# Complex products of an SSM setup, and the rotation after its scan, issued on GpSimd instead of VectorE

**Trace summary.** One profiled execution on the slowest core, in us unless ns is written; L12 is line 12 of the kernel. 1 busy time (PEld: TensorE's weight loads), 2 busy tenths in 40 slices (PEclk: granted clock), 3 DMA queues, 4 the chain that ended last, 5 costly groups with the idle time before them and its releaser, 6 DMA issues.

```text
span 8571.0 us, 111123 instructions; the slowest of 8 cores (8542.4 to 8571.0 us)
## 1 busy us (share of the span) xinstructions
PE 6391.0 (75%) x38868; PEld 3263.7 (38%) x38868; DVE 3455.6 (40%) x5268; ACT 1483.1 (17%) x2852; POOL 669.0 (8%) x770
## 2 busy tenths in 40 slices
PE   1226987745899994575998996756899995486897
PEld 1223434422444443332444444432344443252343
DVE  4565234343323226544323225434423226635423
ACT  1112112111111111221111111122111112222111
POOL 0000001101000000001000001111000000001000
PEclk9999998977999996687999998877899997597899
DMA  3111339956232321236232337974332331234333
GB/s 87 50 45 39 35 41 101 106 73 89 30 35 33 40 37 39 47 55 89 30 35 33 40 42 89 99 96 67 44 38 33 36 39 36 57 55 67 47 35 62
DMA packets 882110, 461.06 MB, mean 54 GB/s; under 512 B 331264, under 2 KB 849536, under 8 KB 881536
## 3 DMA queue, kind: packets, MB, share of 16 engines
q0 software_dynamic: 802624, 369.15, 35.5%
q1 hardware_dynamic: 78944, 84.81, 3.1%
HBM read 762.83 MB, written 47.58 MB: 95 GB/s over the span
## 4 chain that ended last, share of the span: by engine, by line
PE 63%; DVE 21%; DMA 7%; issue 5%; ACT 3%; DVEq 1%; SPq 0%; ACTq 0%; POOL 0%; POOLq 0%
PE ps L99 63%; DVE hT_sb L118 4%; DVE hT_sb L114 4%; DVE arena L114 3%; DVE rs L380 3%; DMA wslot<-cacheV 2%; DMA wslot<-a_w_in 2%; DVE arena L118 1%; DVE s L114 1%; DVE s L1213 1%; DMA memk_out<-s 1%; ACT arena L103 1%; DVE s L118 1%; ACT hT_sb L123 1%; DVE s L771 1%
## 5 line engine op out<-in xcount | busy, mean ns | idle before, releaser
L99 PE MATMUL ps<-hT_sb,wslot 128*128 128x512 bf16 (+2 forms) x19712 | 3612.7, 341 | 302.8 <-DVE hT_sb L118 159.3
L99 PEld LDWEIGHTS ps<-hT_sb,wslot 128*128 128x128 bf16 (+1 forms) x19712 | 1648.8, 99 | 2222.7 <-issue 464.7
L99 PE MATMUL ps<-arena,wslot 128*128 128x512 bf16 (+4 forms) x9984 | 1652.5, 322 | 455.7 <-DVE s L114 283.2
L114 DVE TENSOR_TENSOR arena<-s,ps 128x512 bf16<-128x512 bf16 (+1 forms) x880 | 504.4, 584 | 1916.4 <-PE ps L99 1914.7
L99 PEld LDWEIGHTS ps<-arena,wslot 128*128 128x128 bf16 (+1 forms) x9984 | 782.9, 99 | 1273.7 <-issue 487.7
L99 PE MATMUL ps<-arena 128*128 128x256 bf16 (+5 forms) x2848 | 469.0, 352 | 749.2 <-DVE s L118 518.1
L103 ACT ACTIVATE s<-ps 128x512 bf16<-128x512 f32 (+2 forms) x1072 | 485.9, 454 | 3020.3 <-PE ps L99 3020.2
L118 DVE SCALAR_TENSOR_TENSOR xT_sb<-ps,xT_sb 128x512 f32<-128x512 f32 (+1 forms) x640 | 364.4, 586 | 889.3 <-PE ps L99 889.3
L99 PEld LDWEIGHTS ps<-arena 128*128 128x128 bf16 (+2 forms) x2848 | 338.1, 168 | 855.4 <-issue 804.5
L103 ACT ACTIVATE arena<-ps 128x256 bf16<-128x256 f32 (+2 forms) x752 | 339.0, 464 | 1099.2 <-PE ps L99 1092.1
L118 DVE SCALAR_TENSOR_TENSOR hT_sb<-xT_sb,vecs_sb,rs 128x512 bf16<-128x512 f32 (+1 forms) x640 | 439.0, 686 | 69.2 <-DVE hT_sb L118 2.0
(11 more groups left out here) (95 smaller groups left out, 2965.3 us busy)
## 6 DMA issues: line engine op xcount, KB each, us to landing
wslot<-a_w_in POOLq DMA_DIRECT2D x128, 512.0 KB, 9.5
wslot<-ffn_wg POOLq DMA_DIRECT2D x88, 512.0 KB, 5.7
wslot<-ffn_wu POOLq DMA_DIRECT2D x88, 512.0 KB, 7.4
wslot<-a_w_out POOLq DMA_DIRECT2D x64, 512.0 KB, 8.6
wslot<-cacheKT POOLq DMA_DIRECT2D x64, 512.0 KB, 9.5
wslot<-cacheV POOLq DMA_DIRECT2D x64, 512.0 KB, 9.7
wslot<-ffn_wd POOLq DMA_DIRECT2D x64, 384.0 KB, 5.5
wslot<-ffn_wd POOLq DMA_DIRECT2D x64, 320.0 KB, 5.5
```

Of the source, the lines that this page charges most:

```text
L99: return self.op("pe", lambda e: e.matmul(out, lhsT, rhs, start=start, stop=stop), reads=reads, writes=writes, inc=stop)
L114: return self.op(eng, lambda e: e.tensor_tensor(out=out, in0=in0, in1=in1, op=op), reads=reads, writes=writes)
```

**Timings so far.**

| | us |
|---|---|
| median of 2 timed runs | 9178.51 |
| lowest, highest | 9086.52, 9270.5 |
| profiled execution, its own time | 8572.57 |
| span of its slowest core (core 0) | 8571.0 |
| TensorE busy in the span | 6391.0 (75%) |
| VectorE busy | 3455.6 (40%) |
| ScalarE busy | 1483.1 (17%) |
| GpSimd busy | 669.0 (8%), 770 instructions |

**Computes.**

```python
def _ssm_mixer(h, h0_re, h0_im, a_re, a_im, log_dt, b_re, b_im, c_re, c_im, d_skip, w_glu):
    u = h.reshape(bsz, length, N_GROUPS, GROUP)          # 64 groups of 16, 64 complex states each
    dt = jnp.exp(log_dt)[:, None]
    mag = jnp.exp(a_re * dt)
    ab_re, ab_im = mag * jnp.cos(a_im * dt), mag * jnp.sin(a_im * dt)
    ...
    bu_re = jnp.einsum('gpc,blgc->blgp', bb_re, u)
    bu_im = jnp.einsum('gpc,blgc->blgp', bb_im, u)
    acr, aci, bcr, bci = lax.associative_scan(combine, elems, axis=1)   # h_t = ab * h_(t-1) + bu_t
    pr, pi = _cmul(acr, aci, h0_re[:, None], h0_im[:, None])
    hr, hi = pr + bcr, pi + bci
    y = jnp.einsum('gcp,blgp->blgc', c_re, hr) - jnp.einsum('gcp,blgp->blgc', c_im, hi) + d_skip * u
    z = jax.nn.gelu(y.reshape(bsz, length, D_MODEL))
    val, gate = jnp.split(z @ w_glu, 2, axis=-1)
    return val * jax.nn.sigmoid(gate), hr[:, -1], hi[:, -1]
```

**Change tried.** The X and W products of the setup are formed on GpSimd, with two scratch buffers and a region of their own (`Rp`); their results still go to the region `Rb`, which Y and the matmuls use. To make room the integer scratch of the sine is halved, and a sine over 1024 elements is done in two halves. In `mixer_b` the six operations that rotate back after the scans are issued on GpSimd.

```diff
-        qbuf = alloc(1024)
+        qbuf = alloc(512)
 
         def sin_of(out, xin, n, add=0.0, rg=None):
             rg = R if rg is None else rg
+            if n > 512:
+                for h0_ in range(0, n, 512):
+                    sin_of(out[:, h0_:h0_ + 512], xin[:, h0_:h0_ + 512], 512, add=add, rg=rg)
+                return
...
-        def cmul_b(o_re, o_im, a_re, a_im, b_re, b_im, shape_n, a, neg_im=False):
-            x1, x2 = v3(t1[:, :shape_n], a[0]), v3(t2[:, :shape_n], a[0])
+        pt1, pt2 = alloc(JB * 128), alloc(JB * 128)
+        Rp = Reg()
+        Rp.w = R.w
+        Rp.r = list(R.r)
+
+        def cmul_b(o_re, o_im, a_re, a_im, b_re, b_im, shape_n, a, neg_im=False, eng="dve"):
+            ta, tb, rg = (t1, t2, Rb) if eng == "dve" else (pt1, pt2, Rp)
+            x1, x2 = v3(ta[:, :shape_n], a[0]), v3(tb[:, :shape_n], a[0])
...
-            kw = dict(reads=[R, Rb], writes=[Rb])
-            P.tt("dve", x1, a_re, b_re, ALU.mult, **kw)
-            P.tt("dve", x2, a_im, b_im, ALU.mult, **kw)
-            P.tt("dve", o_re, x1, x2, ALU.subtract, **kw)
-            P.tt("dve", x1, a_re, b_im, ALU.mult, **kw)
-            P.tt("dve", x2, a_im, b_re, ALU.mult, **kw)
+            kw = dict(reads=[R, rg], writes=[rg])
+            kwo = dict(reads=[R, rg], writes=[rg, Rb])
+            P.tt(eng, x1, a_re, b_re, ALU.mult, **kw)
+            P.tt(eng, x2, a_im, b_im, ALU.mult, **kw)
+            P.tt(eng, o_re, x1, x2, ALU.subtract, **kwo)
+            P.tt(eng, x1, a_re, b_im, ALU.mult, **kw)
+            P.tt(eng, x2, a_im, b_re, ALU.mult, **kw)
...
-                P.tt("dve", o_im, x1, x2, ALU.add, **kw)
+                P.tt(eng, o_im, x1, x2, ALU.add, **kwo)
...
-            cmul_b(x4(Xr, 8), x4(Xi, 8), ex_r, ex_i, bb_r, bb_i, JB * 128, (JB, 8, 16))
+            cmul_b(x4(Xr, 8), x4(Xi, 8), ex_r, ex_i, bb_r, bb_i, JB * 128, (JB, 8, 16), eng="pool")
...
-            cmul_b(x4(Wr, 8), x4(Wi, 8), ew_r, ew_i, bb_r, bb_i, JB * 128, (JB, 8, 16))
+            cmul_b(x4(Wr, 8), x4(Wi, 8), ew_r, ew_i, bb_r, bb_i, JB * 128, (JB, 8, 16), eng="pool")
...
-        for r_ in (Rb, Rst, Rt):
+        for r_ in (Rb, Rst, Rt, Rp):
...
-            P.tt("dve", zr, m1, cs, ALU.mult, reads=[zreg, tabr[bi]], writes=[zreg])
-            P.tt("dve", zi, m2, sn, ALU.mult, reads=[zreg, tabr[bi]], writes=[zreg])
-            P.tt("dve", zr, zr, zi, ALU.subtract, reads=[zreg], writes=[zreg])
-            P.tt("dve", zi, m2, cs, ALU.mult, reads=[zreg, tabr[bi]], writes=[zreg])
-            P.tt("dve", m1, m1, sn, ALU.mult, reads=[zreg, tabr[bi]], writes=[zreg])
-            P.tt("dve", zi, zi, m1, ALU.add, reads=[zreg], writes=[zreg])
+            P.tt("pool", zr, m1, cs, ALU.mult, reads=[zreg, tabr[bi]], writes=[zreg])
+            P.tt("pool", zi, m2, sn, ALU.mult, reads=[zreg, tabr[bi]], writes=[zreg])
+            P.tt("pool", zr, zr, zi, ALU.subtract, reads=[zreg], writes=[zreg])
+            P.tt("pool", zi, m2, cs, ALU.mult, reads=[zreg, tabr[bi]], writes=[zreg])
+            P.tt("pool", m1, m1, sn, ALU.mult, reads=[zreg, tabr[bi]], writes=[zreg])
+            P.tt("pool", zi, zi, m1, ALU.add, reads=[zreg], writes=[zreg])
```

More of the change, by code:

```diff
@@ L467, in alloc @@
                     return a
-            raise AssertionError("setup scratch overflow")
+            raise AssertionError(f"setup scratch overflow need {n} a={pool_a[1]}/{pool_a[2]} s={pool_s[1]}/{pool_s[2]}")
         def v3(ap, a):
@@ L589, in note @@
                 toks[tok[0]] = tok[1]
-        def cmul_b(o_re, o_im, a_re, a_im, b_re, b_im, shape_n, a, neg_im=False):
-            x1, x2 = v3(t1[:, :shape_n], a[0]), v3(t2[:, :shape_n], a[0])
+        pt1, pt2 = alloc(JB * 128), alloc(JB * 128)
[5 more added lines that the diff above has]
+            x1, x2 = v3(ta[:, :shape_n], a[0]), v3(tb[:, :shape_n], a[0])
             x1 = x1.rearrange("p a (b c) -> p a b c", b=a[1])
             x2 = x2.rearrange("p a (b c) -> p a b c", b=a[1])
-            kw = dict(reads=[R, Rb], writes=[Rb])
-            P.tt("dve", x1, a_re, b_re, ALU.mult, **kw)
-            P.tt("dve", x2, a_im, b_im, ALU.mult, **kw)
-            P.tt("dve", o_re, x1, x2, ALU.subtract, **kw)
-            P.tt("dve", x1, a_re, b_im, ALU.mult, **kw)
-            P.tt("dve", x2, a_im, b_re, ALU.mult, **kw)
+            kw = dict(reads=[R, rg], writes=[rg])
[5 more added lines that the diff above has]
+            P.tt(eng, x2, a_im, b_re, ALU.mult, **kw)
             if neg_im:
-                P.stt("dve", o_im, x1, -1.0, x2, ALU.mult, ALU.subtract, **kw)
+                P.stt("dve", o_im, x1, -1.0, x2, ALU.mult, ALU.subtract, **kwo)
             else:
-                P.tt("dve", o_im, x1, x2, ALU.add, **kw)
+                P.tt(eng, o_im, x1, x2, ALU.add, **kwo)
         for j0 in range(0, 32, JB):
```

**Outcome.** The edit cost 1.7% of the run time.

The changed kernel is slower: ratio 1.0172 to the kernel before, 95% interval 1.01 to 1.0244, which leaves open whether it is slower by as much as 2%. Its median is 9261.03 us of 11 runs (8683.87 to 9622.05), that of the kernel before 8619.43 us of 10 (8568.38 to 9430.66), the two of the table further up among them. In many executions of either kernel the cores of one die (half of the eight) had a lower granted clock and a longer span, which is why the medians lie above the profiled times; the ratio, and the median spans of a die that are compared further down, leave them out. The ratio goes by three executions of the changed kernel, 8683.87, 8687.47 and 8788.33 us; by the first two alone it is 1.013.

The account below looks back on a forecast made before the run. Both changed places were taken as bound by VectorE, TensorE mostly waiting. Setup savings of 128 to 65 us against scan-loop losses of 10 to 160 us netted -118 to +95 us, near zero: 9180 us predicted, range 8540 to 9290 us.

Parts of the forecast that it names:

- A net effect near zero: Whole kernel: setup saving and scan-loop loss together come to -118 to +95 us, near zero in the middle; same time 0.72.
- the gain of 65 to 128 us: Setup, sixteen passes: 128 us saved if a moved operation takes 0.79 us on GpSimd, 65 us if it takes 1.58 us.
- The 9180 us: Whole kernel: the predicted time of the changed kernel, within a range of 8540 to 9290 us.
- This half of the prediction: Scan loop, 32 steps: nothing overlaps, so moving the rotation only adds time, 10 us at the low bound, 160 at the high.
- can then run beside the phase and sine work: Setup: twelve X and W operations, 9.5 us, leave VectorE and overlap its remaining work, though not freely.
- the prediction's formula for the setup: Setup: the loop through GpSimd takes about 14.7 us (Y product and matmuls) plus ten GpSimd operations per pass.
- 26.5 us a pass: Setup: VectorE's own need per pass, 34.55 us less 9.5 us moved, plus about 1.5 us for halved sines.
- the prediction had put them at 1.5 us: Setup: VectorE's extra time per pass for sines cut in halves, about 1.5 us.

**Why the prediction was wrong.**

A net effect near zero was forecast as the likeliest case, with the gain in the setup and the loss in the scan loop nearly cancelling. Measured was a slowdown of 1.7% (interval 1.0 to 2.4%): the loss came, and of the gain of 65 to 128 us only some 15. The 9180 us stood on the first two executions of the kernel before (9086.52 and 9270.5 us), whose median with eight more is 8619.43 us. That the changed kernel's median of 9261.03 us lies within the stated 8540 to 9290 us is no support for the sum: the range was drawn that wide for the differences between executions of one kernel.

**The main cause of the slowdown is the rotation after the scans.** It stands in a chain with nothing beside it: the scans must be done, ScalarE's copies wait for its result, and VectorE's next step waits for those copies, because there is one set of buffers. Six 512-element operations in a row take 8.28 us on GpSimd and 4.67 us on VectorE, and 32 steps came out 123 us longer in the two loops. With only the rotation moved, the kernel was about 115 us slower; with only the setup changed, about 9 us faster. TensorE's clock had no part in the loops' loss: over fifteen steps the granted clock is 0.50 and TensorE's busy time 86.5 us with or without the move. Whether a second set of buffers would have hidden the slower rotation was not tried.

**This half of the prediction was right.** It said that moving the rotation only adds six times the difference of one operation, and about 0.3 us of handing over, in each of 32 steps. With the measured 1.38 us for each GpSimd operation with its gap (8.28 / 6) in place of 0.79 us that formula gives 32 x (6 x 0.59 + 0.3) = 123 us. The Trainium skill, GPSIMD Engine Reference, section 3.1, gives 1.96 times VectorE's time for a longer `tensor_tensor`. The trace has 1.26 against 0.69 us at this size, 1.82 times.

**The step that failed is that the X and W products on GpSimd "can then run beside the phase and sine work", each engine at its own speed.** By the prediction's formula for the setup, a pass is 14.7 us plus ten GpSimd operations; at 1.38 us that is 28.5 us, about 6 us saved in each of 16 passes, some 97 us. Measured were 32.5 us (first setup) and 32.8 us (second) against 35.1 and 34.9 us before: 32.5 us over the fourteen intervals between passes. The limit was not the path through GpSimd that the formula follows: beyond each setup's first pass the Y products did not wait for GpSimd (in one pass its last operation ended at 333.28 us, and they started at 336.33 us, right behind VectorE's own sines). The limit was VectorE, whose work had been put at 26.5 us a pass and took longer.

The reason is that the two engines' operations stretch each other. Beside GpSimd, VectorE's 512-element `tensor_scalar` took 1.09 us and its two-input phase step (a `scalar_tensor_tensor` that takes whole turns off the phase) 1.35 us; with the same halved sines and all arithmetic on VectorE they took 0.43 and 0.69 us. VectorE's block of phase and sines, from the phase product to the products of the next pass, was 13.57 us in the changed kernel, 9.71 us with the halved sines alone, and 7.36 us before. So 2.35 us of the 6.2 us are the halves (four trips to ScalarE instead of two; the prediction had put them at 1.5 us) and 3.9 us the stretching. With these the prediction's 26.5 us for VectorE become about 31.3 us (26.5 + 0.85 + 3.9), most of the way to the measured pass. Whole sines beside GpSimd brought a pass only to 32.2 us, since GpSimd's operations were stretched in their turn, though with the shorter ends of the setup they brought the first normalisation 26.6 us forward on core 0, where halved sines brought it 13.9 us (rotation on VectorE in both). In a plain test, half of the rotation on each engine with neither waiting for the other's data, VectorE's operations went from 0.69 to 1.28 us and GpSimd's from 1.26 to 1.58 us, and the scan loop took the same 239.6 us as with all six on VectorE; the six took 5.16 us against 4.67 us, and one of ScalarE's copies (0.62 us) moved beside them.

The Trainium skill, SBUF — State Buffer, "Who interferes with whom", says that a VectorE instruction with two SBUF inputs, or in a two-port mode, and a GpSimd instruction that reads SBUF take turns on a shared port. The traces agree in kind. VectorE's product with one input in PSUM stayed at 0.29 us beside GpSimd in the setup, which also fits. The Trainium skill's "exclusive lock" in that section is a little stronger than the split rotation shows: 5.16 us where the busy times of the six, each taken alone, add up to 5.85 us.

**The ends of the setup gave back most of what the passes saved.** Up to the first normalisation the kernel gained only 15.5 us, which adds up as follows on core 0 (over all eight cores the mean gain is 11.8 us). The fourteen intervals saved 32.5 us. Between the two setups 10.6 us were lost, and before the first pass another 8.9 us: there GpSimd's twelve operations have nothing to run beside and take 15.1 us in place of about 9.5 us, and the sines in halves cost more trips to ScalarE. GpSimd also issues the weight loads. The first ones left at 36.18 us before and leave at 664.94 us now, behind the products. The setup's own inputs arrive 11.3 us sooner (in all three kernels with X and W on GpSimd, and in none of the four others), but the store of the last pass then landed in 9.34 us where 2.5 us is usual. From the last pass to the first normalisation it took 8.9 us longer, of which by estimate about 2.4 us are that pass's halved sines (9.71 against 7.36 us). So 32.5 and 11.3 us were gained, and 10.6, 8.9 and 8.9 us lost. The loads' part is read from the traces; no run moved the loads alone.

**The forecast of a sum near zero rested on the setup's saving.** With that at the measured 15 us in place of some 97, and the loops at 123 us, the same sum gives 108 us more, near the 114.9 us between the profiled executions.

**What to carry to other kernels.**

Moving an operation to an idle engine pays only if something else runs meanwhile: follow who reads the result and who waits for that reader, and where the chain is closed count the slower engine's extra time in full. Do not count two-input VectorE work and GpSimd work on SBUF as parallel; estimate their time from the sum of the two, not the longer (5.16 us here, where the sum was 5.85 us). And before giving an engine arithmetic, look at what else is in its queue: here the first loads issued from it moved behind the arithmetic, from 36.18 to 664.94 us.

**What the runs showed of the hardware.**

GpSimd and VectorE stretch each other's operations in both directions. In the setup, a GpSimd operation that takes 1.26 us alone took 2.31 us beside a 1024-element VectorE product that kept its 1.22 us. A VectorE operation as small as the 128-element step after the mask (diagonal added) took 0.99 us instead of 0.35 us when it met one on GpSimd:

```profile
319.05 0.29 DVE L114 TENSOR_TENSOR arena<-ps,arena 128x128 f32<-128x128 f32 x1 [0.46 <-ACT s L123]
319.45 0.99 DVE L118 SCALAR_TENSOR_TENSOR s<-arena 128x128 bf16<-128x128 f32 x1
```

Both start while GpSimd works on a product of its own, from 318.99 to 320.29 us. The first reads one input from PSUM and keeps its time; the second reads two inputs from SBUF and ends 0.15 us after GpSimd does.
